# Two transformer blocks on one core: weight highs in two parts, a by-token start of an output product, and three reordered waits

## What was changed

The copy to a high is cut after 512 columns, and GpSimd's first low waits for the first part alone. The second half of `out` (the attention rows) waits for each token tile's low instead of all four. The convolution's inverse moves between the two loops of the memory's turning. The key turns are interleaved with the compression product. `ox` takes banks 0, 1, 6, 7 instead of 0 to 3, and its products for tokens 2 and 3 stand where fillers stood. Eighteen instead of sixteen pieces of the query product run ahead of the attention. The projections of the second block begin with the part that is ready first. Two highs are issued earlier in ScalarE's order.

```diff
--- before.py
+++ after.py
@@ -169,8 +169,9 @@
     p.use(0, 1)
     p.rows("vx", a["w_kv_x"], 1024, 2, 2, readers="X")
     p.columns("qx", a["w_q_x"], [0, 256, 512, 768])
+    p.use(0, 1, 6, 7)
+    p.rows("ox", a["w_o_x"], 0, 2, 4, readers="V")
     p.use(0, 1, 2, 3)
-    p.rows("ox", a["w_o_x"], 0, 2, 4, readers="V")
     for s, (k0, n) in enumerate(FF_PARTS):
         g = p.group(f"gu{s}", "T", "A")
         for k in range(k0, k0 + n):
@@ -277,6 +278,7 @@
     ntile = {(t[0], t[1]): i for i, t in enumerate(NT)}
     splits = [c for c in plan.chunks if c.split]
     split_rank = {c.n: i + 1 for i, c in enumerate(splits)}
+    first_rank = {c.n: i + 1 for i, c in enumerate(c for c in splits if low_pieces(c) > 1)}
     low_before, low_count = {}, 0
     for c in splits:
         low_before[c.n] = low_count
@@ -435,6 +437,7 @@
 
         raw_in = [sem(f"raw_in{i}") for i in range(RAW)]
         wh_done, wl_done, chunk_used = sem("wh_done"), sem("wl_done"), sem("chunk_used")
+        wh_first = sem("wh_first")
         dense_done, dense_a, dense_v = sem("dense_done"), sem("dense_evac_act"), sem("dense_evac_dve")
         act_chain, dve_chain, pool_chain = sem("act_chain"), sem("dve_chain"), sem("pool_chain")
         x_in = [sem(f"x_in{j}") for j in range(ST)]
@@ -548,9 +551,11 @@
 
         STEPS = 2 * ST * PER_GROUP + 2
 
+        QX_FIRST = 18
+
         def head_pieces(it):
 
-            return pieces("qx")[16 + 4 * it:20 + 4 * it]
+            return pieces("qx")[QX_FIRST + 4 * it:QX_FIRST + 4 * it + 4]
 
         def tail_piece(i):
             return lstm_piece(2 * LH) + sum(TAIL_N[:i])
@@ -796,7 +801,10 @@
                         evacuated(pool, G["memkv"].tiles[-1])
                         own.link(pool.tensor_copy(th[:, 0:8 * P], bc(small[:, 94:95], [P, 8 * P])))
                         own.tell(pool.tensor_copy(tl[:, 0:8 * P], bc(small[:, 94:95], [P, 8 * P])), spread_zero)
-                    pool.wait_ge(wh_done, split_rank[c.n])
+                    if c.n in first_rank:
+                        pool.wait_ge(wh_first, first_rank[c.n])
+                    else:
+                        pool.wait_ge(wh_done, split_rank[c.n])
                     low, full, high = split_slot(c, wl), split_slot(c, raw), split_slot(c, wh).bitcast(F32)
                     if c.group.mode == "I":
                         own.tell(pool.tensor_tensor(low, full, high, ALU.subtract), wl_done)
@@ -804,6 +812,8 @@
                     width = len(c.kts) * c.cols
                     for o in range(0, width, LOW):
                         cs = slice(o, min(o + LOW, width))
+                        if o == LOW:
+                            pool.wait_ge(wh_done, split_rank[c.n])
                         ins = pool.tensor_tensor(low[:, cs], full[:, cs], high[:, cs], ALU.subtract)
                         if o + LOW < width:
                             own.mark(ins, wl_done)
@@ -949,7 +959,11 @@
                         group_used(act, "proj2_3")
                     if c.group.mode == "I":
                         act.wait_ge(spread_zero, 1)
-                    own.tell(act.copy(split_slot(c, wh), split_slot(c, raw)), wh_done)
+                    top, full = split_slot(c, wh), split_slot(c, raw)
+                    if c.n in first_rank:
+                        own.mark(act.copy(top[:, 0:LOW], full[:, 0:LOW]), wh_first)
+                        top, full = top[:, LOW:], full[:, LOW:]
+                    own.tell(act.copy(top, full), wh_done)
 
             def stat(key, src, width):
 
@@ -1145,9 +1159,9 @@
                     square(j, rms[:, 56 + j:57 + j])
                     own.link(act.activation(rms[:, 56 + j:57 + j], rms[:, 56 + j:57 + j], ACT.Identity,
                                             bias=eps_col[:, 0:1], scale=1.0 / D))
+                high(g.chunks[2].n + 1)
                 own.link(act.activation(rms[:, 63:64], eps_col[:, 0:1], ACT.Sqrt))
-                for c in g.chunks[2:]:
-                    high(c.n + 1)
+                high(g.chunks[3].n + 1)
                 for j in range(ST):
                     i = STATS.index((yname, j))
                     if j == ST - 1:
@@ -1179,7 +1193,7 @@
             post_halves("out", "yo", "hx", 0, G["vx"].chunks[0], G["vx"].chunks[2])
             for j in range(4):
                 vx_out(j)
-            pieces_out(pieces("qx")[0:16])
+            pieces_out(pieces("qx")[0:QX_FIRST])
 
 
             def x_high(hd):
@@ -1254,6 +1268,7 @@
             act.wait_ge(b2_const, 2)
             evac("v2", lambda t, src: own.tell(
                 act.copy(vext[:, t, :, 0:LV], src[:, :].rearrange("p (h v) -> p h v", h=LH)), dense_a))
+            high(G["o2"].chunks[0].n + 1)
             act.wait_ge(gr_max, 1)
             own.tell(act.activation(gate_rows[:, 5, :], gate_rows[:, 5, :], ACT.Exp, scale=-1.0), gr_em)
             for ct in range(4):
@@ -1502,7 +1517,7 @@
                     own.tell(dve.tensor_tensor(dst, TB[r % 2][:, 0:n * P].rearrange("p (k t) -> p k t", k=n),
                                                top.bitcast(F32), ALU.subtract), lo_done)
 
-            def ql(phase, j):
+            def ql(phase, j, between=None):
 
                 i = ntile[phase, j]
                 first, gain = NT[i][3], NT[i][5]
@@ -1517,6 +1532,8 @@
                     else:
                         gv = gcol[:, gain + 4 * b:gain + 4 * b + n]
                         own.tell(dve.tensor_tensor(q, src, bc(gv[:, :, None], [P, n, P]), ALU.mult), q_ready)
+                if between:
+                    between()
                 for b in range(NT[i][2]):
                     r = first + b
                     dst, n = turned(i, b, 1)
@@ -1614,7 +1631,7 @@
                         ins = dve.tensor_tensor(f[HD * odd:HD * odd + HD, :, g * NCMP:(g + 1) * NCMP], tokens,
                                                 bc(peT[ps, i, odd::2, None], [HD, CMP // 2, NCMP]), ALU.add)
                         own.tell(ins, dense_v) if g == odd == 1 else own.link(ins)
-            rot_copy(2), rot_copy(3), rope_k(0), rope_k(1), rot_copy(4), rot_copy(5), rope_k(2), rope_k(3)
+            rot_copy(2), rot_copy(3), rope_k(0), rope_k(1), rot_copy(4), rope_k(2), rot_copy(5), rope_k(3)
             rot_copy(6), rot_copy(7)
 
 
@@ -1752,10 +1769,8 @@
                 if s == STAT_STEP + 1:
                     xn("mem", 0, D)
                     xn("mem", 1, D)
-                if s == SUM_STEP + 1:
-                    conv_inverse()
                 if MEM_STEP + 1 <= s < MEM_STEP + 3:
-                    ql("mem", s - MEM_STEP - 1)
+                    ql("mem", s - MEM_STEP - 1, between=conv_inverse if s == SUM_STEP else None)
             first, second, third, last = ATT_ORDER
             xn("att", first, 512)
             own.link(branch_out(2 * ST - 1))
@@ -2244,7 +2259,7 @@
                 turn(phase, 0)
                 product(c[2], 3, xh, xl)
                 if phase != "h4":
-                    keep_warm(4, SB[0])
+                    keep_warm(4, bank[2] if phase == "hf" else SB[0])
                 turn(phase, 1)
                 rest(3)
 
@@ -2255,7 +2270,7 @@
                 for i, (c, k) in enumerate(tiles):
                     product(c, k, xTh, xTl, part=(0, S // 2))
                     if phase == "hf" and i == 2:
-                        keep_warm(4, SB[0])
+                        keep_warm(4, bank[3])
                     if 0 <= i - lag < 2:
                         turn(phase, 2 + i - lag)
                 low_all(phase)
@@ -2401,9 +2416,12 @@
             dense("kcvc", xTh, xTl)
             turn_rot(2), turn_rot(3)
             dense("gates", xTh, xTl)
-            turn_rot(4), turn_rot(5)
+            turn_rot(4)
             evacuated(pe, G["kcvc"].tiles[0])
-            dense("cmp_kc", fk, None)
+            first, last = G["cmp_kc"].chunks
+            product(first, 0, fk, None)
+            turn_rot(5)
+            product(last, 0, fk, None)
             turn_rot(6), turn_rot(7)
             evacuated(pe, G["gates"].tiles[0])
             for j in range(ST):
@@ -2527,7 +2545,6 @@
                     mm.then_inc(conv_ss, 1)
                 if s == SUM_STEP + 1:
                     pe.wait_ge(conv_rms, 1)
-                    keep_warm(5, bank[3])
                     pe.wait_ge(conv_inv, 1)
                     pe.matmul(bank[3][:, :], ones[:, :], cdiag[:, :, :], start=True, stop=True).then_inc(conv_bc, 1)
                 if MEM_STEP <= s < MEM_STEP + 2:
@@ -2540,10 +2557,9 @@
                     pe.wait_ge(o_taken, 2 * ST - 3 + k)
                 product(c[0], k, xTh, xTl)
                 turn("att", ATT_ORDER[k])
-            pe.wait_ge(s_taken, 4 * ST * PER_GROUP)
-            keep_warm(8, SB[0])
-            low_all("att")
             for k in range(ST):
+                row = NT[ntile["att", k]]
+                pe.wait_ge(lo_done, row[3] + row[2])
                 product(c[1], k, xTh, xTl)
             last_half(c, xTh, xTl, "hx")
```

(23 more changed lines are left out.)

## The program it belongs to

```python
# first block
y = concat(conv_mixer_out / rms, nsa_out / rms)        # [512, 1024], each half normed by itself
x = x + rmsnorm(y @ w_out, norm_mix_post)
q = rmsnorm(x, norm_x_pre) @ w_q_x                     # 4 heads of 256
k, v = split(rmsnorm(mem, norm_mem) @ w_kv_x)          # 256 memory tokens
x = x + rmsnorm(softmax(q k^T / 16) v @ w_o_x, norm_x_post)
x = x + rmsnorm((silu(g) * u) @ w_down, norm_ffn_post) # g, u = rmsnorm(x) @ w_gate_up
# second block
y = gate0 * (h_mlstm @ w_proj_mlstm) + gate1 * (h_na @ w_proj_na) + gate2 * (h_mem @ w_proj_mem)
x = x + y @ w_out
x = x + square(relu(rmsnorm(x) @ w_up)) @ w_down
```

## Where the time went without the edit

| what | number |
|---|---|
| median of three runs | 1695.55 us |
| profiled execution | 1696.4 us, its span 1694.7 us |
| TensorE busy | 1661.1 us, 98% of the span |
| VectorE, ScalarE, GpSimd busy | 616.4, 664.9, 736.8 us |
| mean granted TensorE clock | 0.999 |
| copy to a high (L952), 128x2048, mean | 1.88 us, 127 of them |
| low (L807), 128x512, median | 1.31 us, four for a chunk |
| one product, four k tiles of 128x512, twelve matmuls | 2.72 us from one to the next |
| convolution's inverse on VectorE (L1670, L1671) | 0.18 and 0.69 us |
| high of the second chunk of the cross output | starts at 457.46 us |

### Its profile

How to read it: one execution, slowest core, us unless ns; L and a number is a source line. 1 busy time by engine, 2 the same in 40 slices (tenths; PEclk the granted TensorE clock), 3 DMA queues, 4 the chain that set the end, 5 groups by cost and what they waited for, 6 DMA issues and landing times. The chain is left out here.

```text
span 1694.7 us, 23049 instructions
## 1 busy us (share of the span) xinstructions
PE 1661.1 (98%) x8890; PEld 1335.7 (79%) x8890; DVE 616.4 (36%) x1156; ACT 664.9 (39%) x1013; POOL 736.8 (43%) x639
## 2 busy tenths in 40 slices
PE   9999999999999999999999999999999999999999
PEld 7777778877779888888878786767788888888887
DVE  5431865433242111011147343544556331212131
ACT  5223577454353432212245434434553441323130
POOL 5223343463144444644525544333355354544543
PEclk9999999999999999999999999999999999999999
DMA  5243101441033243433222234212264223232321
GB/s 181 75 149 97 63 29 55 143 142 58 26 99 100 76 124 100 145 96 82 99 77 75 100 108 141 85 56 90 68 210 161 86 81 110 83 100 99 100 100 50
DMA packets 152945, 166.09 MB, mean 98 GB/s; under 512 B 11959, under 2 KB 114434, under 8 KB 152835
## 3 DMA queue, kind: packets, MB, share of 16 engines
q1 hardware_dynamic: 145232, 151.20, 27.8%
q10 hardware_dynamic: 7602, 13.41, 2.2%
HBM read 155.68 MB, written 9.30 MB: 97 GB/s over the span
## 5 line engine op out<-in xcount | busy, mean ns | idle before, releaser
L807 POOL TENSOR_TENSOR w_low<-raw,w_high 128x512 fp32r<-128x512 f32 x501 | 668.5, 1368 | 845.1 <-ACT w_high L952 844.5
L952 ACT CAST w_high<-raw 128x2048 fp32r<-128x2048 f32 x127 | 239.0, 1882 | 234.0 <-PE bank L2321 221.1
L2326 PE MATMUL bank<-xT_high,w_high 128*128 128x512 f32 (+1 forms) x672 | 248.2, 375 | 0.0
L2327 PE MATMUL bank<-xT_low,w_high 128*128 128x512 f32 (+1 forms) x672 | 247.7, 374 | 0.0
L2315 PE MATMUL bank<-w_high,hid_high 128*128 128x512 f32 x432 | 168.4, 390 | 0.0
L2316 PE MATMUL bank<-w_high,hid_low 128*128 128x512 f32 x432 | 168.1, 389 | 0.0
L2330 PE MATMUL bank<-xT_high,w_low 128*128 128x512 f32 (+1 forms) x672 | 156.4, 374 | 0.7 <-POOL w_low L807 0.7
L2213 PE MATMUL bank<-xT_high,w_high 128*128 128x512 f32 (+1 forms) x360 | 150.4, 418 | 0.5 <-DVE share L2095 0.3
L2326 PEld LDWEIGHTS bank<-xT_high,w_high 128*128 128x128 f32 x672 | 126.5, 188 | 22.3
L2327 PEld LDWEIGHTS bank<-xT_low,w_high 128*128 128x128 f32 x672 | 126.5, 188 | 22.3
L2215 PE MATMUL bank<-xT_high,w_low 128*128 128x512 f32 (+1 forms) x360 | 141.0, 392 | 0.0
(11 more groups left out here) (433 smaller groups left out, 2564.6 us busy)
## 6 DMA issues: line engine op xcount, KB each, us to landing
raw<-in_w_in SPq DMA_DIRECT2D x33, 1024.0 KB, 5.1
raw<-in_w_down SPq DMA_DIRECT2D x26, 1024.0 KB, 5.0
raw<-in_w_gate_up SPq DMA_DIRECT2D x44, 512.0 KB, 5.0
raw<-in_w_up SPq DMA_DIRECT2D x16, 1024.0 KB, 5.3
raw<-in_w_kv_x SPq DMA_DIRECT2D x8, 1024.0 KB, 5.5
raw<-in_w_out SPq DMA_DIRECT2D x8, 1024.0 KB, 5.2
gate_dram<-qbuf ACTq DMA_DIRECT2D x20, 256.0 KB, 2.0
sg<-gate_dram ACTq DMA_DIRECT2D x6, 768.0 KB, 4.7
```

The source lines that it names most:

```text
L807: ins = pool.tensor_tensor(low[:, cs], full[:, cs], high[:, cs], ALU.subtract)
L952: own.tell(act.copy(split_slot(c, wh), split_slot(c, raw)), wh_done)
L2326: pe.matmul(ps[:, t0:t1], ch[:, k, cs], xh[:, k, t0:t1], start=q == 0, stop=False)
L2327: pe.matmul(ps[:, t0:t1], ch[:, k, cs], xl[:, k, t0:t1], start=False, stop=False)
```

## Forecast, written ahead of the run

TensorE was taken to bound the kernel, so only gaps and fillers count; 4.5 + 2.5 + 2 + 1.2 + 1 + 1.7 = 12.9 us, about 12 kept, gave 1683.5 us, range 1678.5 to 1689.5.

## Measured

Run time went down by 1.2%.

The kernel after takes 1675.39 us (median of four runs, 1675.29 to 1675.7) against 1696.09 us before (1694.1 to 1696.69): 20.7 us less, a ratio of 0.988 with a 95% interval of 0.9864 to 0.9895.

What follows compares the result with a forecast made beforehand.

Steps and rivals of the forecast that it cites:

- That TensorE bounds the kernel: Whole span: TensorE is busy 98% at clock 0.999, so only its gaps, some 34 us, and filler matmuls can be won.
- The weight lows: TensorE's waits for GpSimd's lows, 5.8 us in 9 waits: GpSimd starts about 1.3 us earlier, winning 4.5 us.
- The attention part by token: Start of the attention part, 305.78 to 308.30 us: the by-token start removes everything from filler to next product, 2.5 us.
- The convolution's inverse: Ends a 1.4 us filler and a 1.8 us wait, but softmax holds VectorE there; taken as 1 us.
- The key turns: TensorE's waits at the key turns: 1.2 of 1.5 us won.
- The query pieces: TensorE's waits for the scaled queries, 2.4 us, fall by about 2 us with two pieces ahead.
- The cross output: Two products move into gaps holding fillers: about 3.2 us won, later lows of the next chunk leave 1.7 net.
- The second block's projection: The projection's changed order hides no wait that the trace shows: 0 us.
- The strongest way to the other side: Split lengthens ScalarE's 127 copies by about 0.2 us each; mostly reaching TensorE, it gives 1708 us; chance of slower 0.02.
- the 0.9 that the forecast took off its sum: Terms summed to 12.9 us; about 12 was kept, as gaps closed open partly elsewhere.

## Review

### Why the prediction was right in its direction and too small

The largest single cause of the outcome, and the main cause of the miss, is weight lows that reached TensorE late: 9.9 of the 20.7 us by the starts of the matmuls, where the forecast had 4.5. The split copy and the earlier highs on ScalarE, put on the old kernel alone, take it from 1696.69 to 1686.95 us, 9.7 less. The reordered stages on TensorE and VectorE give about as much. Added to that kernel they bring it from 1686.95 to 1675.39 us, 1.6 of it a stretch at the lower clock that is gone; alone, they bring the kernel before from 1697.09 to 1687.29 us, 9.8 less. For those stages the forecast was near.

- That TensorE bounds the kernel, and that only its gaps and fillers can be won: right. Its idle time was 33.6 us and is 24.3.
- The weight lows, forecast at 4.5 us: this is the step that failed. In the two traces the lows come 9.9 us cheaper. The forecast took the 5.8 us that TensorE's waits list against GpSimd's lows at one line (6.5 with a second one) and expected 4.5 of them back. In a stream of matmuls spaced by 0.227 us, each is drawn 0.39 to 0.50 us long; the tail hides a short wait altogether and takes 0.25 to 0.3 us off a long one. Two starts 1.25 us apart are a loss of 1.02 us, listed as 0.75. The weight loads of the same trace list 11.9 us for the same releaser, against 2.5 after. By the Trainium skill, "Perfetto Trace Analysis", section "Tensor Engine Instruction (MATMUL, LD_WEIGHTS)", the end of a matmul in a profile is estimated from its size; these rows agree.
- That the split alone carries this term was too simple as well. In the cross output and in the first block's last product (down2) a table load of 1.28 us for a square root stood ahead of a high (moving it is worth 1.0 and 0.9 us). In the second block's output gate product (o2) two such loads, an exponential and four silu operations of 0.63 us each stood there (1.6 us). The forecast passed over both moves. With them alone put back the kernel took 1678.76 us, 3.4 us more; with the split alone put back 1682.63 us, 7.2 more; with both 11.9 more.
- The clock was not in the forecast, which read 0.999 for the whole span. In the kernel before it fell to 0.5 (1.2 instead of 2.4 GHz) behind two waits of 1.0 us for lows in the cross output, and the products in that stretch cost 1.6 us more. Without split and early highs it fell three times in the profiled run, each time behind or amid such waits, for 4.7 us in all; in the two traces of the kernel after it does not fall. The waits make a fall likely and no more. In all traces there are six places with two waits of 1.0 us in a row, and the clock fell behind five of them; the sixth is in the kernel before, at 958 us. It also fell twice with no low wait ahead, and the kernel with its three falls ran with a mean clock of 1.0 in other runs. The Trainium skill, "TensorE: Matmul & The Clock Gate", section "What's actually happening", says that activity releases a throttled default; falls behind waits are in line with that. What decides between the cases stays open.
- The attention part by token, forecast 2.5 us: measured 2.6. The convolution's inverse, 1: measured 0.8; VectorE is busy without a pause from 212 to 222 us there, as the forecast said. The key turns, 1.2: 1.4. The query pieces, 2: 2.6. The cross output, 1.7: 1.9 in the traces, and putting its products back costs 1.9 us; the wait for its second chunk's lows came as forecast, 1.2 us instead of 1.5.
- The second block's projection, forecast at 0 for want of a visible wait: nothing showed there. But ahead of it 1.4 us were lost that the forecast didn't see. GpSimd's lows now start earlier and meet VectorE's lows of the memory heads, which take 1.31 and 1.68 us instead of 0.69, and TensorE waits 1.3 us for the transposes behind them.
- The strongest way to the other side, a split copy that costs 0.2 us each on the path: the two parts take 2.07 us instead of 1.9, and of this only 0.1 us was seen on TensorE, at a low of the second chunk. ScalarE's other copies ended in time. Another 0.2 us was lost at the start, where the granted clock rose later; with the split copy kept and the early highs put back it rose as before, and the 0.2 us were not lost.
- The forecast also had nothing for 1.0 us in the attention at 196 us and 0.4 at 354 us, which went with the split copy and come back when the copy is made whole. At the first of them TensorE waited for VectorE, and a VectorE multiply with both inputs in SBUF took 1.68 us beside a GpSimd low in the kernel before. With the split copy the low had ended, and it took 0.69 us. The 1.4 us at the memory heads are the same meeting with the opposite sign.

The range was too narrow for one term read from one view: 5.4 us more on the lows and 1.6 on the clock take 1683.5 to 1676.5. The rest comes to about 1.5 us more gain: 1.4 at 196 and 354 us, 0.9 on the reordered stages and the 0.9 that the forecast took off its sum, less 1.4 at the memory heads and 0.3 at the start.

### What to carry to other kernels

A wait of TensorE in a stream of matmuls is read from the spacing of starts, or from its weight loads, not from the idle time between drawn matmuls: here 11.9 us stood against 6.5. Where a chain of copy, subtract and multiply has to refill a buffer, let the second engine start on the first part of the copy, and look for what the first engine does just ahead of that copy, a table load above all. An earlier start on GpSimd has to be checked for what VectorE does at that moment: here it cost 1.4 us at one place and won 1.0 and 0.4 at two others.

### What the runs showed of the hardware

- A VectorE tensor_tensor with both inputs in SBUF took 0.69 us alone, and 1.31 and 1.68 us when it started 0.55 us into GpSimd tensor_tensors of 1.30 and 1.70 us, ending 0.55 us behind each; with one input in PSUM it took 0.69 us beside GpSimd. The Trainium skill, "SBUF — State Buffer", section "SBUF: two separate sides", calls the port pair of the two an exclusive lock for a whole instruction; the lengths roughly agree, with 0.55 us left behind GpSimd's end where 0.69 us is the whole instruction alone.
- TensorE's granted clock fell in stretches that follow waits, but also twice in the second block's window attention, a stage of small matmuls (at 1191 us in the old kernel with only split and early highs, at 1205 us in the changed kernel with the early highs put back). Each fall cost about 1.6 us, and the place changed from kernel to kernel. The kernel with split and early highs undone ran between 1685.77 us (mean clock 1.0) and 1691.81 us (0.997), while the kernel after stays within 0.5 us in eight runs.
- A copy of 128x2048 from float32 to fp32r takes 1.91 us on ScalarE, of 128x512 0.62 and of 128x1536 1.45 to 1.47: the cut costs 0.16 us, some of it covered, as the second part starts 0.09 us before the first ends.
